# A decoder layer on one core: the order of low parts at the feed-forward entry, and of the sample attention and the matrix memory

### What does this kernel compute?

```python
z = x @ w_in                                    # streams of both mixers
# group A: mLSTM matrix memory, 4 heads x 128, per chunk
S = einsum('bhtd,bhsd->bhts', q, k) * exp(Dlog - m_t)
num = S @ v + g * (q @ C)
den = S.sum(-1) + g * (q . n)
h = num / maximum(abs(den), exp(-m_t)) * sigmoid(o_pre)
C = gC * C + sum_s wk[s] * k[s] v[s]^T;  n = gC * n + sum_s wk[s] * k[s]
# group B: sparse attention, 8 heads x 64: an indexer chooses top-k keys per query
s = where(valid, q . k_sel * 64**-0.5, -inf);  o = softmax(s) @ v_sel
# block output
x = layer_norm(ALPHA * x + concat(h_m, h_a) @ w_out, ln1)
x = layer_norm(ALPHA * x + (silu(x @ w_gate) * (x @ w_up)) @ w_down, ln2)   # 1024 -> 2816 -> 1024
```

### What was edited?

At the feed-forward entry, the low part of the second weight slot is made by VectorE, the first one by GpSimd a tile earlier, the third ahead of the tile before the last, and the last tile of `x1` is turned in the middle of the second product instead of after it. In the sample attention, half of VectorE's copies of turned key pages go behind the first normalisation, and the two turned outputs have PSUM banks 1 and 2 of their own. In the matrix memory the gate columns are turned into bank 0 ahead of the second turned output, the sample scores and keys are issued between the argument spreads and the decay spreads, the wait for the load of `mo` goes to the first gating, and ScalarE makes each block's exponentials one block sooner. In the later down products one weight sum stands after column group 11 instead of 12.

```diff
@@ -697,12 +697,8 @@
 
             def out_turn(g):
                 pe.wait_ge(smp_out, g + 1)
-                if g:
-                    pe.wait_ge(smp_done, g)
-                else:
-                    pe.wait_ge(smp_put, 2)
                 for q in range(4):
-                    mm = pe.transpose(PS[3][:, q * P:(q + 1) * P], o_s[:, q * P:(q + 1) * P], ident)
+                    mm = pe.transpose(PS[1 + g][:, q * P:(q + 1) * P], o_s[:, q * P:(q + 1) * P], ident)
                 mm.then_inc(smp_oT, 1)
 
             pe.wait_ge(att_masked, units_before[N2])
@@ -721,6 +717,7 @@
             turn(1)
             out_turn(0)
             values(1)
+            pe_columns(pe)
             out_turn(1)
 
         def key_destination(n):
@@ -765,12 +762,11 @@
             take(1)
 
         def dve_samples(dve):
-            def pages(g):
-                for n in range(GB * PAGES * g + 1, GB * PAGES * (g + 1), 2):
-                    dve.wait_ge(smp_kT, n + 1)
-                    if g:
-                        dve.wait_ge(smp_scores, g)
-                    dve.tensor_copy(key_destination(n), PS[n % T_RING].rearrange("p (q n) -> p q n", q=4)).then_inc(smp_kdve, 1)
+            def page(n):
+                dve.wait_ge(smp_kT, n + 1)
+                if n >= GB * PAGES:
+                    dve.wait_ge(smp_scores, 1)
+                dve.tensor_copy(key_destination(n), PS[n % T_RING].rearrange("p (q n) -> p q n", q=4)).then_inc(smp_kdve, 1)
 
             def bias(g):
                 dve.wait_ge(smp_scores, g + 1)
@@ -788,7 +784,7 @@
 
                 dve.wait_ge(smp_oT, g + 1)
                 for e in range(2):
-                    lo, at = 64 * e, 3 * 512 + NT * e
+                    lo, at = 64 * e, (1 + g) * 512 + NT * e
                     src = psum[lo:lo + 64, at:at + 4 * (P + 2 * NT)].rearrange("p (q x) -> p q x", x=P + 2 * NT)[:, :, 0:P]\
                         .rearrange("p q (b y) -> p q b y", y=SMP)[:, :, :, 0:NT]
                     c = dve.tensor_copy(qT[lo:lo + 64, :, SEQ + 16 * g:SEQ + 16 * g + 16]
@@ -796,10 +792,13 @@
                 c.then_inc(smp_done, 1)
 
             dve.wait_ge(att_turned, turns_before[N2])
-            pages(0)
+            for n in range(1, GB * PAGES, 2):
+                page(n)
             bias(0)
-            pages(1)
+            page(GB * PAGES + 1)
             norm(0)
+            for n in range(GB * PAGES + 3, 2 * GB * PAGES, 2):
+                page(n)
             dve_rows_round(dve)
             bias(1)
             norm(1)
@@ -1026,32 +1025,29 @@
             act.activation(v3[0:R3], mv3[0:R3], ACT.Copy).then_inc(sample_split, 1)
             act.wait_ge(smp_values, 1)
             act.wait_ge(a_turned, 1)
-            act.activation(w_s[0:R3, :], PS[3][0:R3, 72:72 + MH], ACT.Exp)
+            act.activation(w_s[0:R3, :], PS[0][0:R3, 72:72 + MH], ACT.Exp)
             for src, dst, func, scale in ((0, acol, ACT.Copy, 1.0), (CK * MH, emcol, ACT.Exp, -1.0)):
-                act.activation(dst[:, 0:LAST, :], PS[3][:, src:src + LAST * MH].rearrange("p (c h) -> p c h", h=MH),
+                act.activation(dst[:, 0:LAST, :], PS[0][:, src:src + LAST * MH].rearrange("p (c h) -> p c h", h=MH),
                                func, scale=scale)
-                act.activation(dst[:, LAST, 0:1], PS[3][:, src + LAST * MH:src + LAST * MH + 1], func, scale=scale)
-            act.activation(cn[:, :, :, P], PS[3][:, 96:96 + NB * MH].rearrange("p (b h) -> p h b", b=NB), ACT.Copy)\
+                act.activation(dst[:, LAST, 0:1], PS[0][:, src + LAST * MH:src + LAST * MH + 1], func, scale=scale)
+            act.activation(cn[:, :, :, P], PS[0][:, 96:96 + NB * MH].rearrange("p (b h) -> p h b", b=NB), ACT.Copy)\
                 .then_inc(a_put, 1)
 
         def pe_columns(pe):
 
             pe.wait_ge(smp_kact, NB)
             pe.wait_ge(smp_kdve, NB)
-            pe.wait_ge(smp_exp, 2)
-            pe.wait_ge(smp_out, 2)
-            pe.wait_ge(smp_done, 2)
             pe.wait_ge(row_step, ROWS_DONE)
             pe.wait_ge(nst_in, 16)
             for c in range(LAST):
-                pe.transpose(PS[3][:, c * MH:(c + 1) * MH], a_row[:, tile_cols(c)], ident[0:MH, 0:MH])
-                pe.transpose(PS[3][:, (CK + c) * MH:(CK + c + 1) * MH], m_row[:, tile_cols(c)], ident[0:MH, 0:MH])
+                pe.transpose(PS[0][:, c * MH:(c + 1) * MH], a_row[:, tile_cols(c)], ident[0:MH, 0:MH])
+                pe.transpose(PS[0][:, (CK + c) * MH:(CK + c + 1) * MH], m_row[:, tile_cols(c)], ident[0:MH, 0:MH])
             for at, row in ((LAST * MH, a_row), ((CK + LAST) * MH, m_row)):
                 for h in range(MH):
-                    pe.matmul(PS[3][SMP * h:SMP * h + SMP, at:at + 1], row[:, SEQ:T], ident[0:MH, h:h + 1],
+                    pe.matmul(PS[0][SMP * h:SMP * h + SMP, at:at + 1], row[:, SEQ:T], ident[0:MH, h:h + 1],
                               start=True, stop=True, skip_group_check=True, tile_position=(0, SMP * h))
-            pe.transpose(PS[3][0:R3, 72:72 + MH], w_row, ident[0:MH, 0:MH])
-            pe.transpose(PS[3][:, 96:96 + NB * MH], n_rows[0:NB * MH, :], ident[0:NB * MH, 0:NB * MH])\
+            pe.transpose(PS[0][0:R3, 72:72 + MH], w_row, ident[0:MH, 0:MH])
+            pe.transpose(PS[0][:, 96:96 + NB * MH], n_rows[0:NB * MH, :], ident[0:NB * MH, 0:NB * MH])\
                 .then_inc(a_turned, 1)
 
         def pe_mlstm(pe):
@@ -1074,7 +1070,7 @@
                           start=True, stop=True, skip_group_check=True).then_inc(spread_ps, 1)
 
             def sample_scores():
-                pe.wait_ge(spread_taken, SPREADS)
+                pe.wait_ge(spread_taken, 2)
                 for h in range(MH):
                     at = SMP * h
                     mm = pe.matmul(PS[0][at:at + SMP, 0:SMP], mkT[:, h, SEQ:T], mq[:, h, SEQ:T],
@@ -1082,6 +1078,7 @@
                 mm.then_inc(s_ps, 1)
 
             def sample_keys():
+                pe.wait_ge(spread_taken, 3)
                 for h in range(MH):
                     for part in range(3):
                         at = SMP * part
@@ -1091,6 +1088,7 @@
 
             def sample_outputs():
                 pe.wait_ge(st_done, 1)
+                pe.wait_ge(spread_taken, 2 + MH)
                 pe.wait_ge(c_in, 16 * 2 * MH)
                 for h in range(MH):
                     at = SMP * h
@@ -1186,14 +1184,18 @@
             pe.wait_ge(pool_made, ONES_SET)
             pe.wait_ge(row_act, 5)
             pe.wait_ge(row_step, ROWS_DONE + 2)
+            pe.wait_ge(smp_exp, 2)
+            pe.wait_ge(smp_out, 2)
             spread_samples()
-            for part in range(2):
-                if part == 0:
-                    pe.wait_ge(a_put, 1)
-                for h in range(MH):
-                    spread(spread_no(part, h, 0), part, h, 0)
+            pe.wait_ge(a_put, 1)
+            for h in range(MH):
+                if h in (1, 2):
+                    pe.wait_ge(smp_done, h)
+                spread(spread_no(0, h, 0), 0, h, 0)
             sample_scores()
             sample_keys()
+            for h in range(MH):
+                spread(spread_no(1, h, 0), 1, h, 0)
             pe.wait_ge(mv_loaded, 16 * (LAST + 3))
             pe.wait_ge(pool_made, ONES_SET)
             sample_outputs()
@@ -1237,7 +1239,7 @@
                 c = ORD[n]
                 r = rows(c)
 
-                act.wait_ge(spread_taken, 1 if c == LAST else SPREADS if c < 4 else SPREADS + 2 * MH)
+                act.wait_ge(spread_taken, 1 if c == LAST else 1 + MH if c < 4 else SPREADS + 2 * MH)
                 for h in range(MH if c < LAST else 1):
                     w = wt[:, h, tile_cols(c)]
                     e = act.activation(w, w, ACT.Exp, bias=acol[:, c, h:h + 1])
@@ -1281,10 +1283,12 @@
             act.wait_ge(a_put, 1)
             weights(0)
             keys(0)
+            weights(1)
             for n in range(CK):
                 if n + 1 < CK:
-                    weights(n + 1)
                     keys(n + 1)
+                if n + 2 < CK:
+                    weights(n + 2)
                 if n <= MH:
                     take_outputs(n)
                 if n == 5:
@@ -1396,6 +1400,8 @@
                 dve.wait_ge(sample_split, 2)
                 dve.tensor_tensor(kts[0:R3], PS[1][0:R3, :].rearrange("p (h n) -> p h n", h=MH),
                                   w_s[0:R3, :].unsqueeze(2).to_broadcast([R3, MH, P]), ALU.mult).then_inc(sample_split, 1)
+
+            def sample_keys_low():
                 dve.wait_ge(kw_done, 1)
                 dve.tensor_tensor(kts3[SMP:2 * SMP], kts[SMP:2 * SMP], kts3[SMP:2 * SMP].bitcast(F32), ALU.subtract)\
                     .then_inc(sample_split, 1)
@@ -1430,6 +1436,8 @@
 
                 c = ORD[n]
                 r = rows(c)
+                if n == 0:
+                    dve.wait_ge(mo_loaded, 16)
                 dve.wait_ge(h_ps, n + 1)
```

(41 more changed lines are left out.)

### What did one profiled run look like?

The page is one execution under the profiler, slowest core; times in us unless marked ns, Lnnn a source line. Parts: engine busy times, 40 slices in busy tenths (PEclk is TensorE's granted clock), DMA queues, the critical chain, the costliest instruction groups (busy, mean ns, idle before and its releaser), DMA issues.

```text
span 1545.1 us, 28871 instructions
## 1 busy us (share of the span) xinstructions
PE 1499.2 (97%) x11167; PEld 1384.8 (90%) x11167; DVE 955.3 (62%) x2021; ACT 500.2 (32%) x1134; POOL 501.1 (32%) x550
## 2 busy tenths in 40 slices
PE   8999999999999999889999999999999999999998
PEld 8996799999997766588779999999999999999986
DVE  3008599999983665474455565656656466565686
ACT  4336533321234566263244212222122221222310
POOL 3630165512210001334246523434234342343430
PEclk9999999999999999999999999999999999999999
DMA  6210231223215301835001101212011120111221
GB/s 192 73 47 16 70 97 43 69 70 103 83 67 187 108 29 43 229 110 175 1 28 56 55 28 56 62 35 69 28 56 61 36 69 28 55 60 38 71 94 72
DMA packets 102070, 110.72 MB, mean 72 GB/s; under 512 B 16650, under 2 KB 89486, under 8 KB 101938
## 3 DMA queue, kind: packets, MB, share of 16 engines
q1 hardware_dynamic: 101298, 106.80, 21.7%
q0 software_dynamic: 640, 2.10, 0.4%
HBM read 88.82 MB, written 19.95 MB: 70 GB/s over the span
## 4 chain that ended last, share of the span: by engine, by line
PE 54%; DVE 2%; POOL 1%; issue 1%; ACT 0%; DVEq 0%
PE bank L2046 26%; PE bank L2096 13%; PE bank L1665 5%; PE bank L2388 3%; PE bank L2069 3%; DVE weight_sum L2186 1%; PE bank L2380 1%; PE bank L1167 0%; PE bank L1854 0%; PE bank L1170 0%; POOL c_and_n_sample L1317 0%; PE bank L1133 0%; PE bank L1153 0%; PE bank L1661 0%; DVE y_acc L2344 0%
## 5 line engine op out<-in xcount | busy, mean ns | idle before, releaser
L1964 POOL TENSOR_TENSOR weight_split<-gate_up,weight_split 128x512 fp32r<-128x512 f32 x128 | 167.6, 1314 | 313.6 <-ACT weight_split L1960 311.8
L2684 PE MATMUL bank<-w_split,xT_split 128*128 128x256 f32 (+1 forms) x1950 | 248.9, 285 | 2.9 <-ACT w_split L2759 1.8
L2684 PEld LDWEIGHTS bank<-w_split,xT_split 128*128 128x128 f32 (+1 forms) x1950 | 235.8, 188 | 7.2 <-issue 3.7
L2046 PE MATMUL bank<-x_split,weight_split 128*128 128x272 f32 (+1 forms) x1920 | 239.9, 284 | 0.0
L2046 PEld LDWEIGHTS bank<-x_split,weight_split 128*128 128x128 f32 x1920 | 236.6, 188 | 0.0
L2096 PE MATMUL bank<-hidden_split,weight_split 128*128 128x352 f32 x1296 | 212.3, 323 | 1.7 <-DVE y_acc L2344 1.5
L2096 PEld LDWEIGHTS bank<-hidden_split,weight_split 128*128 128x128 f32 x1296 | 207.5, 188 | 5.0 <-DVE y_acc L2344 3.8
L2046 PE MATMUL bank<-x_sums,weight_split 128*128 128x256 f32 (+1 forms) x1440 | 181.5, 284 | 0.0
L2046 PEld LDWEIGHTS bank<-x_sums,weight_split 128*128 128x128 f32 x1440 | 177.8, 188 | 0.0
L3022 DVE TENSOR_SCALAR_CACHE_REDUCE chosen<-scores,level 128x384 uint8<-128x384 f32 (+2 forms) x198 | 174.3, 943 | 1.2
L1960 ACT ACTIVATE weight_split<-gate_up 128x512 fp32r<-128x512 f32 x128 | 79.3, 629 | 259.6 <-PE bank L2046 78.6
(11 more groups left out here) (346 smaller groups left out, 2141.5 us busy)
## 6 DMA issues: line engine op xcount, KB each, us to landing
w_unit<-in_w_in_dram SPq DMA_DIRECT2D x15, 1024.0 KB, 5.6
gate_up<-in_w_gate_dram SPq DMA_DIRECT2D x22, 512.0 KB, 3.5
gate_up<-in_w_up_dram SPq DMA_DIRECT2D x22, 512.0 KB, 3.6
down_weight<-in_w_down_dram SPq DMA_DIRECT2D x36, 256.0 KB, 2.7
scratch_dram<-feature_stage SPq DMA_DIRECT2D x36, 176.0 KB, 1.8
scores<-in_x_prompt_dram SPq DMA_DIRECT2D x8, 512.0 KB, 4.2
out_dram<-stage SPq DMA_DIRECT2D x32, 128.0 KB, 1.7
out_weight<-in_w_out_dram SPq DMA_DIRECT2D x16, 256.0 KB, 6.8
```

Of the source, the lines that this page charges most:

```text
L1964: pool.tensor_tensor(slot(e, 1), part_source(e), slot(e, 0).bitcast(F32), ALU.subtract).then_inc(slot_lo, 1)
L2046: mm = pe.matmul(PS[BANK_OF[j] + c][:, 0:CW[c]], slot(e, a)[:, k, :], XPARTS[j][:, b, k, CO[c]:CO[c] + CW[c]], start=(j in BEGINS and k == ...
L2684: mm = pe.matmul(out, tokens, w[:, b, k, :], start=((k, a, b) == terms[0]), stop=((k, a, b) == terms[-1]))
```

### What were the times without the change?

| | |
|---|---|
| time, median of 3 runs | 1549.42 us (1548.25 to 1549.83) |
| the profiled execution: its own time | 1547.07 us |
| its span in the profile | 1545.1 us |
| PE busy | 1499.2 us (97%) |
| DVE, ACT, POOL busy | 955.3, 500.2, 501.1 us |
| sample attention and matrix memory in the span | about 611 to 690 us |
| feed-forward products begin | 806.44 us |

### What was expected?

The prediction took TensorE (97% busy) to bound the kernel, so only its idle time and slowed stretches could be won. It summed 4.3 + 5.1 + 0.5 = 9.9 us, so 1539.5 us, range 1535.5 to 1544.

### Faster or slower?

The changed kernel takes 1533.59 us (median of 5, 1532.69 to 1535.39), the kernel before 1549.42 us beside it (1548.25 to 1552.46). The profiled execution of after has the median's time, 1533.59 us (span 1531.8 us). That of before was a quick one: 1547.07 us against a median of 1549.42. So the spans differ by 13.3 us only, and the missing 2.4 us have to be found in other executions of the old order.

A forecast was written before the change was run, and what follows sets the result against it.

The forecast's parts named there:

- the weight sum: Down products: moving one weight sum by one column group was to give 0.5 us, as an estimate.
- the entry: Feed-forward entry: sharing out low parts and turning the last tile earlier were to give 4.3 us.
- the memory: Sample attention and matrix memory: the new order and exponentials one block ahead were to give 5.1 us together.
- the first wait: Feed-forward entry: TensorE's 2.51 us wait for two GpSimd low parts was to end, with one given to VectorE.
- the slow stretch behind it: Feed-forward entry: 48 matmuls at 160 ns each, against 135 ns later; most of this 1.1 us was to go.
- the second wait: Feed-forward entry: TensorE's 2.01 us wait for the last token tile was to fall to some 0.5 us by earlier turning.
- the sample outputs hang on the state load: Sample attention: outputs began at 649.64, the last state load landed at 649.5; they can move only as it does.
- the 0.8 us counted for that: Sample attention: with the attention ahead of it, the last state load and sample outputs were to move about 0.8 us.
- the 0.4 us for the gate load: Matrix memory: 0.4 us was to come from the first prompt weighing no longer waiting for the gate load.
- The loop's waits of 4.7 us: Matrix-memory loop: TensorE's 4.7 us waiting for VectorE's spread takes; making ScalarE's exponentials one block ahead should return 3.9 us.
- The way to a slower end: ScalarE's wait for later spreads holding up the loop, VectorE's low part delaying the last tile: some 1553 us; slower 0.03.

### Why was the prediction too small?

The direction was right, and so was the mechanism of two of the three parts, in the main; the time, 1533.6 us, lies 2 us below the range of 1535.5 to 1544. Outright: the change is worth 15.8 us. By itself the new feed-forward entry gave 5.9 us, the new order of the sample attention and the matrix memory 5.7 us, and the moved weight sum 4.0 us; that is 15.6 us, so the three add up, within the 1.5 to 2.5 us by which each of these gains is uncertain (their 95% intervals). The forecast had 4.3, 5.1 and 0.5 us; of the 5.9 us that it missed, the weight sum makes 3.5, the entry 1.6 and the memory 0.6.

**The step that failed is the weight sum: "0.5 us as an estimate".** The moved sum was given a small price with no row behind it. It had to be costed for nine down stages, and there it was worth 4.0 us. With the sum after column group 12, VectorE's addition of two halves of the weights, 0.68 us alone, started while GpSimd made a low part in the same memory, and took 1.16 us; the next addition to the result came late, and the weight load of a later group waited 0.48 us. With the sum moved alone, to group 11 (before GpSimd's low part) the kernel took 1545.61 us, and to group 13 (after it) 1545.84 us, against 1549.58 us. Both spare the meeting and both win about 4 us, so the meeting is the cause, and not that the sum came late. The page of before held the size: the weight loads of the down products had stood idle for 5.0 us, 3.8 us of it behind that addition, while the matmul line beside it showed 1.7 us. The prediction's rows had matmul waits only, and none from the down stages. The Trainium skill, in "SBUF — State Buffer", section "SBUF: two separate sides", says that a VectorE instruction with two inputs in this memory and a GpSimd instruction that reads it contend for one shared port pair, and that whichever starts first holds it for its whole instruction while the other waits. The traces agree within 0.15 us: the sum inside the low part ended 0.55 us after it, and when the sum started first it kept its 0.69 us and the low part grew from 1.29 to 1.58 us.

**The feed-forward entry was the right mechanism, and its size was too small: 4.3 us forecast, 6.5 us by the traces, 5.9 us by the medians.** Even the forecast's own terms, 2.51 us for the first wait, 1.1 for the slow stretch behind it and 1.5 off the second wait, make 5.1 us and not 4.3. The first wait (for two low parts in a row on GpSimd) went away with the slow stretch behind it, as forecast. The second fell from 2.01 to 1.23 us, not to 0.5. What was missed is a second slow stretch: behind the second wait the granted clock was 0.61 and 0.54 for 4 us, 312 matmuls took 39.68 us there and 38.16 us afterwards, so 1.5 us. The last row that the prediction read already held it: 21 matmuls in 4.24 us, 202 ns each, against 122 ns after the change. Only the wait in front of them was read. With the turning of the last tile put back behind the second product the second wait was 2.00 us again, yet the clock stayed at full level: the entry lost only 0.65 us. So sharing the low parts between GpSimd and VectorE, which removes the first wait, carries nearly all of the entry's gain (5.85 of 6.5 us). That the clock holds behind the second wait alone rests on one trace. Why the clock falls behind the second wait only where the first one is there is not settled; that the first stretch was slow is not needed, since one trace had it at nearly full speed (48 matmuls in 6.11 us) and still fell at the second. The Trainium skill describes in "TensorE: Matmul & The Clock Gate", section "What's actually happening", a gate that throttles by default and that recent activity opens, with levels of 1.2 and 2.4 GHz; the traces show the two levels, as a granted clock of 0.50 and 1.00.

**Sample attention and matrix memory: 5.1 us forecast, 5.7 us measured alone, but the sum was made up otherwise.** That the sample outputs hang on the state load was right: afterwards TensorE waited 3.4 us for it and they began at 650.07 us, against 649.64 us before. But the load did not come sooner with the attention ahead of it (issued at 641.6 us against 641.0), and the 0.8 us counted for that cannot be seen: in the mean of four traces each, of the old order and of the new, this part took 39.2 and 38.9 us (from the masks' matmuls to the first sample output), while the old order's traces differ among themselves by 2.5 us. Whether a lighter load would let the sample outputs begin sooner was not tried, and the 0.4 us for the gate load were not measured by themselves. The loop's waits of 4.7 us fell to 0.5 us, as forecast for ScalarE's exponentials a block ahead. The row that the forecast leaned on did not say who ended VectorE's idle 2.25 us; with the exponentials late again the profile names ScalarE once (2.23 us). With that one edit taken back the waits were 4.3 us and the kernel took 1539.53 us, 5.9 us more than with it (4.7 us by the ratios to the kernel before on each chip); so without this edit nearly the whole gain is lost, and the reordered scores and keys by themselves give at most a small part; the edit was not tried alone. It is more than the waits because waits of 2 us in the loop are followed in some executions by a stretch at a lower clock. From the first sample output to the output projection the old order took 49.3 and 49.8 us in two traces where the granted clock stayed at 1.00 in the loop, and 52.5 us in one where it was 0.66 over 5 us; the new order took 45.8 to 46.6 us in three traces. So the waits alone are worth some 3.4 us, near the 3.9 forecast, and the clock up to some 2.9 us more. That 5.1 us came near 5.7 us is partly luck: a term that did not show was made up for by one that had not been counted. Before's profile was the quickest of four traces of that code, by 2 to 5 us. This is also why its span lies only 13.3 us above that of after when the medians differ by 15.8 us.

**The way to a slower end** (ScalarE held up by the wait for all later spreads, VectorE late for the last tile) did not occur: TensorE waited 0.5 us in the loop, and VectorE's low part began at 798.90 us, took 1.53 us (GpSimd's low parts of the tile before had run since 798.35 us, so here too the two engines met) and was over before the last tile's sum at 801.25 us.

### What carries over to other kernels?

When VectorE and GpSimd both work on SBUF operands, look whether a short VectorE instruction starts inside a long GpSimd one; here moving it to either side cost nothing, and in a loop each meeting on the critical path counts as often as the loop runs. Read a matmul group's idle time together with that of its weight loads, and measure a repeated stage from start to start: 0.45 us times nine hides below every list of the longest waits. A wait of 2 us of TensorE may cost a slow stretch on top, in some executions only, so take the old code's spread over several executions before the gain is sized from one profile.

### What did the runs show of the hardware?

- Two waits in a row were followed by something else than the second alone: 2.5 us and then 2.0 us were followed by a fall of the clock after the second in four traces of four; 2.0 us alone in one trace of one was not. The cause is open.
- The same instructions from the sample attention to the end of the memory took 87.6 to 92.5 us in four traces of the old order, and 84.7 to 84.9 us in three of the new order. From the first sample output on, with the loop in it, it was 49.3 to 52.5 us and 45.8 to 46.6 us: the lower the clock in the loop of the old order, the longer the time, and in the new order, with waits of 0.5 us, no window of 5 us from 660 to 680 us was slow.
- A VectorE addition of two SBUF operands (128x512, fp32) took 0.68 us alone and 1.16 us when it started 0.68 us into a GpSimd subtraction of 1.29 us.
